# First stage of a streaming encoder layer: means of squares two units behind, and another pattern for norms, transposes and values

## The edit

Only the order of the list changes; no engine's code does. The queue of units that wait for their means of squares is two long instead of one, and it is first in, first out. Values of a chunk's tiles: chunk 0 stays as it was, in chunks 1 to 3 they move from units 2, 3, 4 to units 0, 1, 5, and in chunk 4 from units 2 to 5 to units 0 to 3. The norms of the next chunk's tiles stay behind units 0, 1, 2 and their transposes behind units 2, 3, 4; chunk 4 has four tiles, so tile 13 goes ahead (norm behind unit 5 of chunk 2, transposes behind unit 1 of chunk 3), and tiles 14 to 16 are dealt as in the other chunks.

```diff
     def unit(typ, i, c):
         step("qa", typ, i, c, banks=[bk.rot(0, 5)], blocks=[(typ, i, 0)])
-        flush()
         waiting.append((typ, i, c))
+        flush(2)
-    def flush():
-        while waiting:
-            step("qb", *waiting.pop(), banks=[bk.use(5)])
+    def flush(n):
+        while len(waiting) > n:
+            step("qb", *waiting.pop(0), banks=[bk.use(5)])
...
+    norms = {(c, n): t for c in range(NCH - 1) for n, t in enumerate(NEW_TILES[c + 1][-3:])}
+    norms[(NCH - 3, 5)] = NEW_TILES[NCH - 1][0]
+    turns = {(c + (n + 2) // 6, (n + 2) % 6): t for (c, n), t in norms.items()}
+    vals = {}
     for c in range(NCH):
-        nxt = NEW_TILES[c + 1] if c + 1 < NCH else []
+        for n, t in zip((2, 3, 4, 5) if c == 0 else (0, 1, 5) if c < NCH - 1 else (0, 1, 2, 3), NEW_TILES[c]):
+            vals[(c, n)] = t
+    for c in range(NCH):
         for n, (typ, i) in enumerate([("k", 0), ("k", 1), ("q", 0), ("q", 1), ("q", 2), ("q", 3)]):
             unit(typ, i, c)
-            if n >= 2:
-                for t in nxt[n - 2:n - 1]:
-                    xb(t)
-                for t in NEW_TILES[c][n - 2:n - 1]:
-                    values(t)
-            for t in nxt[n:n + 1]:
-                step("xa", t)
+            if (c, n) in turns:
+                xb(turns[(c, n)])
+            if (c, n) in vals:
+                t = vals[(c, n)]
+                values(t)
+            if (c, n) in norms:
+                step("xa", norms[(c, n)])
...
-    flush()
+    flush(0)
```

## The program it belongs to

```python
def branch_inputs(x, norm_gain, w_in, q_gain, k_gain):
    h = rmsnorm(x, norm_gain)
    z = h @ w_in
    ...
    q, k, v, ag, pu, pg, ma, mp = jnp.split(z, pts, axis=-1)
    q = rmsnorm(q.reshape(B, N, N_HEADS, HEAD_DIM), q_gain)
    k = rmsnorm(k.reshape(B, N, N_KV_HEADS, HEAD_DIM), k_gain)
    v = v.reshape(B, N, N_KV_HEADS, HEAD_DIM)
```

## Where the time went without the edit

| | |
|---|---|
| time, median of 3 runs | 718.86 us (713.97 to 719.65) |
| profiled execution, its own time | 713.15 us |
| its span, slowest core | 711.5 us (cores 708.4 to 711.5 us) |
| PE busy in the span | 655.2 us (92%) |
| ACT (ScalarE) busy | 336.2 us (47%) |
| DVE (VectorE) busy | 296.2 us (42%) |
| granted TensorE clock, mean of a core | 0.99 to 0.997 |

### Its profile

How to read it: one execution, slowest core, us unless ns; L and a number is a source line. 1 busy time by engine, 2 the same in 40 slices (tenths; PEclk the granted TensorE clock), 3 DMA queues, 4 the chain that set the end, 5 groups by cost and what they waited for, 6 DMA issues and landing times.

```text
span 711.5 us, 12251 instructions; the slowest of 8 cores (708.4 to 711.5 us)
## 1 busy us (share of the span) xinstructions
PE 655.2 (92%) x3868; PEld 345.9 (49%) x3868; DVE 296.2 (42%) x466; ACT 336.2 (47%) x596; POOL 172.0 (24%) x233
## 2 busy tenths in 40 slices
PE   3888889999999899987779999999999999999998
PEld 2444555455555455533223444444455555555554
DVE  3466644320014354456777455554632222122243
ACT  4577858953333233357766877776621111111100
POOL 4000011000036866330010132222323222333300
PEclk9999999999999999999987999999999999999999
DMA  9989875222210212130023534434379866654463
GB/s 207 238 226 102 142 141 84 30 31 45 34 28 15 46 30 46 26 50 1 0 31 72 75 59 61 67 61 67 60 157 194 175 159 142 124 109 68 70 186 145
DMA packets 36271, 64.10 MB, mean 90 GB/s; under 512 B 3665, under 2 KB 18193, under 8 KB 36210
## 3 DMA queue, kind: packets, MB, share of 16 engines
q0 software_dynamic: 17552, 31.27, 29.5%
q1 hardware_dynamic: 18656, 32.05, 16.8%
q10 hardware_dynamic: 2, 0.00, 0.0%
HBM read 82.39 MB, written 12.64 MB: 134 GB/s over the span
## 4 chain that ended last, share of the span: by engine, by line
PE 73%; ACT 9%; issue 7%; POOL 4%; DVE 3%; DMA 3%; ACTq 0%; SPq 0%; DVEq 0%; POOLq 0%
PE psum L973 61%; PE psum L1050 2%; ACT arena L737 2%; PE psum L1076 2%; PE psum L1080 2%; PE psum L1027 2%; DMA gp<-x 2%; PE psum L1066 2%; ACT ga L706 1%; POOL arena L641 1%; ACT ga L681 1%; POOL arena L645 1%; POOL arena L649 1%; DMA ring<-wts 1%; ACT arena L768 1%
## 5 line engine op out<-in xcount | busy, mean ns | idle before, releaser
L973 PE MATMUL psum<-hT,ring 128*128 128x416 bf16 x2000 | 375.3, 341 | 4.2 <-DVE hT L818 3.4
L973 PEld LDWEIGHTS psum<-hT,ring 128*128 128x128 bf16 x2000 | 193.4, 98 | 165.8 <-issue 20.0
L592 POOL DMA_DIRECT2D ring<-wts x116 | 63.7, 551 | 292.8 <-PE psum L973 283.6
L796 ACT ACTIVATE arena<-psum 128x416 bf16<-128x416 f32 x48 | 24.7, 517 | 121.9 <-PE psum L973 121.9
L737 ACT ACTIVATE arena<-psum 128x1024 bf16<-128x1024 f32 (+1 forms) x70 | 65.2, 932 | 17.8 <-PE psum L1050 15.1
L941 DVE SCALAR_TENSOR_TENSOR arena<-arena,psum 128x416 f32<-128x416 bf16 x48 | 28.2, 588 | 109.0 <-PE psum L973 109.0
L871 DVE TENSOR_TENSOR arena<-arena 128x1024 bf16<-128x1024 bf16 (+1 forms) x70 | 45.2, 649 | 52.8 <-ACT arena L737 37.6
L973 PE MATMUL psum<-ga,ring 128*128 128x416 bf16 x320 | 62.9, 339 | 0.8 <-DMA ring<-wts 0.8
L973 PE MATMUL psum<-gp,ring 128*128 128x416 bf16 x320 | 62.9, 339 | 0.0
L973 PE MATMUL psum<-qm,ring 128*128 128x416 bf16 x320 | 58.4, 339 | 0.0
L899 DVE TENSOR_TENSOR arena<-arena 128x860 f32<-128x860 f32 (+1 forms) x20 | 21.4, 1072 | 72.5 <-ACT arena L761 65.7
(11 more groups left out here) (84 smaller groups left out, 627.8 us busy)
## 6 DMA issues: line engine op xcount, KB each, us to landing
ring<-wts POOLq DMA_DIRECT2D x116, 256.0 KB, 4.6
gp<-x SPq DMA_DIRECT2D x16, 512.0 KB, 17.1
yT<-arena SPq DMA_DIRECT2D x28, 208.0 KB, 2.3
arena<-xT SPq DMA_DIRECT2D x6, 832.0 KB, 6.1
scr<-ga SPq DMA_DIRECT2D x1, 3072.0 KB, 33.3
arena<-scr SPq DMA_DIRECT2D x4, 512.0 KB, 6.6
pw_sb<-xT SPq DMA_DIRECT2D x6, 208.0 KB, 4.4
xrx<-xT SPq DMA_DIRECT2D x6, 208.0 KB, 6.1
```

The source lines that it names most:

```text
L592: e.dma_start(out=ring[:, i % RING, :], in_=wts[STORED.index((typ, j))]).then_inc(w_in[i % RING], 16)
L796: e.activation(out=th[:, n_m % 2, w, :], in_=pb[b][:, 0:CH], func=AF.Tanh, scale=0.5).then_inc(emptied[b], 1)
L973: ins = e.matmul(pb[b][:, 0:CH], lhsT=wb[:, kc, :], rhs=src[:, kc, cols(c)], start=(kc == 0), stop=(kc == 7))
```

## Forecast, written ahead of the run

PE was taken to set the first stage's pace, each of its waits paid in full. Terms: -10.6 gross, +6 given back by ScalarE, +1.0 at the flush, sum -3.6 us: 715 us, range 710 to 719.5 us.

## Timing with the edit

Change in run time: -0.47%.

| | before | after |
|---|---|---|
| time, median of 16 runs each | 716.75 us | 713.54 us |
| ratio of the times | | 0.9953, 95% interval 0.9937 to 0.997 |
| profiled execution, its own time | 713.15 us | 710.94 us |
| its span, slowest core (all cores) | 711.5 us (708.4 to 711.5) | 708.4 us (704.7 to 708.4) |
| PE busy, ACT busy, DVE busy | 655.2, 336.2, 296.2 us | 652.4, 336.0, 296.1 us |

The kernel became faster by about 3.4 us (0.0047 of 716.75 us). The work is the same and its order is new, so the difference lies in waits. The ratio leaves out three executions, one before and two after, in which some cores ran at a lower clock.

The account below looks back on a forecast made before the run.

Parts of the forecast that it names:

- Three of four waits for the copy of earlier transposes go, 4.4 us, and chunk 0 keeps its own: PE, chunks 1 to 3: successive transposes get different banks, so three of four copy waits go, about 4.4 us.
- The last tile is transposed a unit earlier, 2.3 us: First stage: tile 16 is transposed a unit earlier, which takes most of PE's longest wait, 2.3 us.
- ScalarE gives back 6 us, 2 us in each of chunks 1 to 3: Chunks 1 to 3: three norms still follow successive units, PE meets the Ln wait later; 2 us lost each, 6 together.
- the 10.6 us that the prediction first took off these waits: First stage, PE: gross gain of 10.6 us from waits for transpose copies, Ln and the last transposed tile.
- Two units behind is worth nothing by itself: Means of squares: bank 5 is single, so each means matmul still waits for the same Ln; no gain.
- The flush costs 1.0 us more: End of the first stage: two units are flushed instead of one, so PE's 1.04 us wait comes once more, +1.0 us.
- The feared way to a slower kernel: Units of q4 to q7: later scaling holds five projection banks, 20 waits of some 0.3 us, 726 us; slower by over 1%: 0.07.

## Looking back

### Why the prediction was right in the sum, and which terms were off

It foresaw 715 us, 3.6 us less, and the kernel took 713.54 us, 3.4 us less by the ratio. The main cause is the new dealing of transposes and values in chunks 1 to 3. There PE's time fell from 17.3, 17.5 and 20.0 us to 15.8, 16.1 and 16.3 us, 6.6 us together. Its waits for VectorE's copies of transposes fell from 6.7 to 0.8 us; its waits for ScalarE's Ln fell by 1.7 us, and new small waits took 1.5 us back. With the new dealing and one unit behind, chunks 1 and 2 gained the same (chunk 3 was spoiled there by a stop of another kind); with two units behind and the old dealing, none of the three gained anything and the kernel was slower (ratio 1.0024). No run separated the transposes' change of banks from the values' new places, which bring it about.

- *Three of four waits for the copy of earlier transposes go, 4.4 us, and chunk 0 keeps its own.* Right in the main: in chunks 1 to 3 they fell from 4.4 to 0.8 us, because two sets of transposes in succession now use different banks: the second set started 0.47 us before the copy of the first. The 0.8 us is in chunk 3, where a value still stands between two sets. Chunk 0's own wait, 1.6 us on the core shown, shrank too, to 0.6 us on six of the eight cores.
- *The last tile is transposed a unit earlier, 2.3 us.* Right, and it decides. With tile 13 not dealt ahead, chunk 3 took 18.5 us instead of 16.3 us and the kernel 1.0016 of its time before. Chunk 4 lost too, because TensorE's clock fell on five of eight cores at its start: the granted clock was 0.51 between 90 and 93 us on core 0, after PE had been busy for 6.3 of 9 us, and eight matmuls took 2.93 us instead of 1.57 us. That is 1.2 instead of 2.4 GHz. The Trainium skill, "TensorE: Matmul & The Clock Gate", section "What's actually happening", knows these two states and ties them to how busy the engine has recently been; the trace agrees on the states with its 0.51 and 1.00.
- *ScalarE gives back 6 us, 2 us in each of chunks 1 to 3.* This is the largest error of size: the waits for Ln left in these chunks are 0.8, 1.1 and 0.2 us, 2.2 us together. They came later, as foreseen, and shorter (five of at most 0.7 us instead of three of up to 1.5 us). With waits that were not foreseen, 1.1 us more for the norm's scaling on VectorE among them, the 10.6 us that the prediction first took off these waits shrank by 4.0 us, to the 6.6 us gained.
- *Two units behind is worth nothing by itself.* Right for chunks 1 to 3 in the old dealing and for chunks 1 and 2 in the new one, wrong for chunk 0. That went from 19.5 to 18.5 us; with two units behind alone, to 18.7 us; with the new dealing and one behind it stayed at 19.5 us. The first means of squares comes a unit later there, and most likely it is the Ln, Exp and scaling that no longer stand in the way of the norms; no run tested this. Some of the 1.0 us is luck: the clock rose 4.8 us after the first unit before and 3.8 us after the change, in the mean of the cores. Where it rose within 4.3 us, chunk 0 took 19.1 to 19.2 us with one unit behind, in either dealing, and 18.3 to 18.9 us with two.
- *The flush costs 1.0 us more.* Too little: 2.3 us of waits. One more wait for Ln was foreseen, and it took 0.81 us. The 1.49 us of the second gate was not: the scaling that frees the second gate's bank stood behind two memsets of 0.91 us on VectorE. With the memsets behind the flush that wait vanished and the 0.81 us stayed (ratio 0.994). With two units behind up to chunk 3 and one from chunk 4 on both vanished, for a wait of 1.09 us there, and the kernel took 0.9925 of its time before, the lowest ratio measured.
- *Not in the sum:* the part from the first scores to the end grew by 0.9 us, while waits for weights grew by 1.0 us. The two go together on the mean of the cores; no run tested that one makes the other.

Chunks 0 to 3 gained 7.6 us instead of the forecast 4.6 us. Of that the flush took 2.6 us up to the first scores of the attention (its waits of 2.3 us and one matmul of means that moved there from chunk 0), the end 0.9 us, and a later start of the first unit, in all likelihood chance, 1.0 us; 3.1 us are left in the mean of the profiled cores. The waits were found rightly, but that the sum came so near is luck: two errors of opposite sign met in it. The feared way to a slower kernel, projection banks held by a later scaling, showed once, as the 1.49 us of one gate, and not in q4 to q7, where the four waits are 0.46, 0.53, 0.46 and 0.53 us as before.

### What to carry to other kernels

Work that shares two banks in turn should be dealt so that two neighbours of the same kind do not meet in one bank, and the last input of a stage should be ready a unit before the stage: here the two together were worth 6.6 us in three chunks. A deeper queue is paid for when it is emptied; empty it where another engine has slack, and look at what else stands in that engine's list at the flush. When a kernel is slower than its waits for semaphores explain, look for a stop that no semaphore ends, at the same instruction on every core.

### What was not expected of the hardware

With the new dealing and the means of squares one unit behind, PE stood still for 2.7 to 3.8 us inside a unit, on all eight cores at the same matmul and with no semaphore to wait for; on each core it went on 2.2 to 2.5 us behind the start of a packet of the instruction queue. With the 3 MB store of the bias table to DRAM cut into two halves, which made it twice as long, the stop was at the same matmul, and a second one of 1.7 to 3.6 us came 255 instructions further on in PE's part of the trace; PE again went on 2.2 to 2.5 us behind such a packet. Each such packet has 16,384 bytes. The Trainium skill, "Advanced Engine Details and Errata", section "ISA Cache", says that instructions are held in lines of 16 KB, 256 instructions each; the size of the packets agrees. That the store holds the packets back is suggested by two things: with the store whole the packet came 1.1 to 2.1 us before its end, and the second stop came only where the second half of the store was under way. Against it, in the changed kernel the packet came 6.3 to 8.4 us before the store's end. It was not shown.

After the first stop the granted clock was 0.50 for 3.4 us on five cores and 6.8 us on three. In the kernel without tile 13 dealt ahead it also fell, on five of eight cores, after a row of waits none of which was longer than 0.96 us. After one wait of 2.33 us, with the old dealing, it fell on one core of eight with one unit behind and on four with two. A store from 8 partitions took as long as one of twice the size from 16: 51 GB/s at a DMA share of 0.45, against 102 GB/s at 0.90.
